# Experts of a mixture layer in blocks of 64 slots, two experts at once in the column halves of the TensorE array

**Profiler page.** How to read it: one execution, slowest core, us unless ns; L and a number is a source line. 1 busy time by engine, 2 the same in 40 slices (tenths; PEclk the granted TensorE clock), 3 DMA queues, 4 the chain that set the end, 5 groups by cost and what they waited for, 6 DMA issues and landing times. The chain is left out here.

```text
span 3132.1 us, 37276 instructions
## 1 busy us (share of the span) xinstructions
PE 2818.6 (90%) x14002; PEld 1882.1 (60%) x14002; DVE 1311.2 (42%) x2807; ACT 747.1 (24%) x1071; POOL 282.9 (9%) x338
## 2 busy tenths in 40 slices
PE   7898999999987998899998898999988698799994
PEld 1487778877754676344442487687656466444442
DVE  0313766666647322311112415657665632311112
ACT  0322222333322112111111323223333222111112
POOL 0000000000101100111101000010110010111101
PEclk9999999999999999999999999999989899899996
DMA  8711121212241123899997421122224123799992
GB/s 281 266 54 54 43 80 58 67 71 86 80 153 40 65 110 117 285 360 363 351 361 255 174 81 55 56 85 83 77 78 165 37 81 119 257 365 355 355 356 94
DMA packets 271151, 506.74 MB, mean 162 GB/s; under 512 B 13904, under 2 KB 157480, under 8 KB 262056
## 3 DMA queue, kind: packets, MB, share of 16 engines
q1 hardware_dynamic: 257192, 454.50, 40.9%
q0 software_dynamic: 13824, 50.34, 4.2%
HBM read 423.53 MB, written 81.26 MB: 161 GB/s over the span
## 5 line engine op out<-in xcount | busy, mean ns | idle before, releaser
L543 PE MATMUL ps<-hhi,whi 128*128 128x512 f32 (+1 forms) x1440 | 451.8, 376 | 15.4 <-DVE hlo L1259 15.3
L837 PE MATMUL ps<-arena 128*128 128x512 f32 x1024 | 447.6, 595 | 6.5 <-DMA arena<-in_expert_w_up 6.5
L543 PE MATMUL ps<-hhi,wlo 128*128 128x512 f32 (+1 forms) x1440 | 423.2, 356 | 0.0
L543 PE MATMUL ps<-hlo,whi 128*128 128x256 f32 (+1 forms) x1248 | 367.3, 357 | 0.0
L837 PEld LDWEIGHTS ps<-arena 128*128 128x128 f32 x1024 | 195.5, 191 | 252.6 <-issue 252.6
L543 PEld LDWEIGHTS ps<-hhi,whi 128*128 128x128 f32 x1440 | 266.2, 192 | 76.5 <-issue 24.4
L543 PEld LDWEIGHTS ps<-hhi,wlo 128*128 128x128 f32 x1440 | 276.3, 192 | 40.8
L1245 DVE TENSOR_TENSOR wlo<-ring,whi 128x1024 fp32r<-128x1024 f32 x120 | 183.9, 1556 | 248.7 <-ACT whi L965 248.7
L543 PEld LDWEIGHTS ps<-hlo,whi 128*128 128x128 f32 x1248 | 240.6, 193 | 29.4
L854 PE MATMUL ps<-arena 128*128 128x512 f32 x512 | 235.8, 603 | 7.6 <-DVE arena L1648 7.6
L1712 POOL TENSOR_TENSOR arena<-arena,kk 128x1024 f32<-128x1024 f32 (+1 forms) x48 | 106.3, 2214 | 1309.7 <-PE ps L646 808.9
(11 more groups left out here) (260 smaller groups left out, 3814.8 us busy)
## 6 DMA issues: line engine op xcount, KB each, us to landing
arena<-in_expert_w_gate SPq DMA_DIRECT2D x64, 1024.0 KB, 5.9
arena<-in_expert_w_up SPq DMA_DIRECT2D x64, 1024.0 KB, 9.2
arena<-in_expert_w_down SPq DMA_DIRECT2D x64, 1024.0 KB, 8.1
ring<-in_w_in SPq DMA_DIRECT2D x30, 2048.0 KB, 8.3
ring<-in_w_mod SPq DMA_DIRECT2D x24, 2048.0 KB, 8.2
yrow<-arena SPq DMA_DIRECT2D x64, 512.0 KB, 8.4
scr<-arena SPq DMA_DIRECT2D x36, 384.0 KB, 2.3
arena<-scr SPq DMA_DIRECT2D x28, 384.0 KB, 4.1
```

Source lines behind the costliest of these rows:

```text
L543: mm = pe.matmul(ps[0:lhsT.shape[1], b, c:c + s1 - s0], lhsT, rhs[:, s0:s1], start=first, stop=last)
L837: mm = pe.matmul(ps[:, 2 + b, :], XT[b][:, k, :], WE[b][:, k * 512:(k + 1) * 512], start=k == 0, stop=k == KD - 1)
```

**Timings so far.**

| what | value |
|---|---|
| median of 3 runs | 3137.19 us (3133.98 to 3148.06) |
| the profiled execution: span from first to last instruction | 3132.1 us |
| TensorE busy | 2818.6 us (90%) |
| VectorE, ScalarE, GpSimd busy | 1311.2, 747.1, 282.9 us |
| moved by DMA | 506.74 MB, mean 162 GB/s |
| mean granted TensorE clock | 0.959 |

**Task.**

```python
D_MODEL = 1024; N_GROUPS = 4; EXPERTS_PER_GROUP = 8; N_EXPERTS = 32
TOP_K = 2; D_EXPERT = 256

def hierarchical_moe(h, wg, bg, we, be, w_gate, w_up, w_down):
    # top-1 group, top-2 experts in it; weights = p_group * softmax(top-2)
    ...
    def expert_block(args):
        xb, e = args
        return (jax.nn.silu(xb @ w_gate[e]) * (xb @ w_up[e])) @ w_down[e]
    # each token: sum over its two experts of weight * expert(token)
```

**Change tried.** BLK becomes 64. Every expert has one first block of 64 slots, block e for expert e, and the blocks beyond are appended behind the 32 first ones (the scan inc starts at 32, and a slot of rank under 64 gets block e12, the expert's own number). Two blocks form a pair again, but a pair is now one tile: XB, XT, hid, hidT and YB exist once, slots 0 to 63 belong to the first expert and 64 to 127 to the second. There is one gather and one store of 128 rows per pair. The products take 64 columns of XT or hidT as the stationary side and write 64 partitions, b = 0 the lower, b = 1 the upper, alternately. Both weight buffers belong to the same pair. Gate and up lie apart in a buffer, so that every transfer has 1024 contiguous elements per partition; the weights come in halves (k 0 to 3, k 4 to 7, down k 0, down k 1), and each half is reloaded when its products are done (gu_mm0, gu_mm1, d_mm0, d_mm1). Both experts of pair 0 are loaded ahead of the router's plan.

The diff, cut to what the prediction speaks of:

```diff
 DE = 256
-BLK = 128
+BLK = 64
 TOPK = 2
-NBMAX = NE + TOPK * TOK // BLK
-NBMAX += NBMAX % 2
+NMORE = TOPK * TOK // BLK
+NBMAX = NE + NMORE
+NPMAX = NBMAX // 2
...
-            def weights(L, i, b, which, e=None):
-                if e is None:
-                    e = sp.value_load(ebi[0:1, bass.ds(2 * i + b, 1)], min_val=0, max_val=NE - 1)
-                w = WE[b]
-                if isinstance(e, int):
-                    sel = slice(e, e + 1)
-                else:
-                    sel = bass.ds(e, 1)
-                if not isinstance(i, int):
-
-                    sp.wait_ge(sem(f"d_mm{L}" if which else f"g_mm{L}"), 2 * i + b - 1)
-                if which == 0:
-                    for n, o in (("expert_w_gate", 0), ("expert_w_up", 256)):
-                        dst = w[:, 0:4096].rearrange("p (k n) -> p k n", k=8)[:, :, o:o + 256]
-                        src = a[n][L].rearrange("e (p k) n -> e p k n", k=8)[sel].rearrange("e p k n -> (e p) k n")
-                        sp.dma_start(dst, src).then_inc(sem(f"wgu{b}_{L}"), 16)
-                else:
-                    src = a["expert_w_down"][L].rearrange("e (p k) n -> e p (k n)", k=2)[sel].rearrange("e p n -> (e p) n")
-                    sp.dma_start(w[:, 4096:6144], src).then_inc(sem(f"wd{b}_{L}"), 16)
+            def weights(L, i, experts):
+
+                for half in range(2):
+                    if not isinstance(i, int) or i:
+                        sp.wait_ge(sem(f"gu_mm{half}_{L}"), i)
+                    for b, sel in enumerate(experts):
+                        for n, o in (("expert_w_gate", 0), ("expert_w_up", 2048)):
+                            src = a[n][L].rearrange("e (p k) n -> e p k n", k=8)[sel][:, :, 4 * half:4 * half + 4, :]
+                            dst = WE[b][:, o + 1024 * half:o + 1024 * half + 1024]
+                            sp.dma_start(dst, src.rearrange("e p k n -> (e p) (k n)")).then_inc(sem(f"wgu{half}_{L}"), 16)
+                for k in range(2):
+                    if not isinstance(i, int) or i:
+                        sp.wait_ge(sem(f"d_mm{k}_{L}"), i)
+                    for b, sel in enumerate(experts):
+                        src = a["expert_w_down"][L].rearrange("e (p k) n -> e p k n", k=2)[sel][:, :, k, :]
+                        dst = WE[b][:, 4096 + 1024 * k:4096 + 1024 * k + 1024]
+                        sp.dma_start(dst, src.rearrange("e p n -> (e p) n")).then_inc(sem(f"wd{k}_{L}"), 16)
+
+            def pair_experts(i):
+
+                return [bass.ds(sp.value_load(ebi[0:1, bass.ds(2 * i + b, 1)], min_val=0, max_val=NE - 1), 1) for b in range(2)]
...
-                for which in range(2):
-                    weights(L, 0, 0, which, 0)
+                sp.dma_start(mc[:, 0:P], a["mc"][:, 0:P]).then_inc(sem("mc_ld"), 16)
+                sp.dma_start(mc[:, P:MCS], a["mc"][:, P + NE * NE:MC]).then_inc(sem("mc_ld"), 16)
+
...
                     for n in range(2):
                         fill((L + 1) * USES + n + 2)
                 with sp.Fori(1, npairs) as i:
-                    for b in range(2):
-                        weights(L, i, b, 0)
-                    for b in range(2):
-                        weights(L, i, b, 1)
-                        stores(i - 1, b, 2 * i + b - 2)
-                for b in range(2):
-                    sp.wait_ge(sem(f"yev_a{L}"), last + b + 1)
-                    sp.wait_ge(sem(f"yev_v{L}"), last + b + 1)
-                    sp.dma_start(yrow[bass.ds((last + b) * BLK, BLK), :], YB[b]).then_inc(sem(f"yst{b}_{L}"), 16)
+                    weights(L, i, pair_experts(i))
+                    stores(i, i * P - P)
+                stores(npairs, npairs * P - P)
                 if L + 1 < DEPTH:
                     vectors(L + 1)
                     modulation_weights(L + 1)
...
-                    mm = pe.matmul(ps[:, 3, 0:2 * NBMAX], OP[:, n, :], OB[:, 1:3, n, :], start=n == 0, stop=n == TOPK * nt - 1)
+                    for b in range(2):
+                        mm = pe.matmul(ps[b * BLK:(b + 1) * BLK, 3, 0:2 * NPMAX], OP[:, n, 0:BLK], OB[:, 1:3, n, b:NBMAX:2],
+                                       start=n == 0, stop=n == TOPK * nt - 1)
                 mm.then_inc(sem("idx_mm"), 1)
...
+                def products(j, more=True):
+
+                    first = isinstance(j, int) and j == 0
+                    pe.wait_ge(sem(f"xt_a{L}"), j + 1)
+                    pe.wait_ge(sem(f"xt_v{L}"), j + 1)
+                    for half in range(2):
+                        pe.wait_ge(sem(f"wgu{half}_{L}"), 64 * j + 64)
+                        for k in range(4 * half, 4 * half + 4):
+                            for b in range(2):
+                                w = WE[b][:, 0:4096].rearrange("p (g k n) -> p g k n", g=2, k=KD)[:, :, k, :]
+                                mm = pe.matmul(ps[b * BLK:(b + 1) * BLK, 2, :].rearrange("p (g n) -> p g n", g=2),
+                                               XT[:, k, b * BLK:(b + 1) * BLK], w, start=k == 0, stop=k == KD - 1)
+                        mm.then_inc(sem(f"gu_mm{half}_{L}"), 1)
+                    if more:
+                        gathered(j + 1)
+                    pe.wait_ge(sem(f"hid{L}"), j + 1)
+                    for k in range(2):
+                        mm = pe.transpose(ps[:, 4, k * P:(k + 1) * P], hid[:, k:DE:2], ident)
+                    mm.then_inc(sem(f"ht_mm{L}"), 1)
+                    pe.wait_ge(sem(f"hidT{L}"), j + 1)
+                    if not first:
+                        pe.wait_ge(sem(f"yev_a{L}"), j)
+                        pe.wait_ge(sem(f"yev_v{L}"), j)
+                    for k in range(2):
+                        pe.wait_ge(sem(f"wd{k}_{L}"), 32 * j + 32)
                         for n in range(2):
-                            for k in range(2):
-                                mm = pe.matmul(ps[:, 5 + n, :], hidT[b][:, k, :],
+                            for b in range(2):
+                                mm = pe.matmul(ps[b * BLK:(b + 1) * BLK, 5 + n, :], hidT[:, k, b * BLK:(b + 1) * BLK],
                                                WE[b][:, 4096 + k * 1024 + n * 512:4096 + k * 1024 + (n + 1) * 512],
                                                start=k == 0, stop=k == 1)
-                        mm.then_inc(sem(f"d_mm{L}"), 1)
-
-                for b in range(2):
-                    gathered(0, b)
-                blocks(0, 16, 1)
+                        mm.then_inc(sem(f"d_mm{k}_{L}"), 1)
+
+                gathered(0)
+                products(0)
                 with pe.Fori(2, npairs) as i:
-                    blocks(2 * i - 2, 16 * i, i)
-                blocks(last, 16 * npairs)
+                    products(i - 1)
+                products(last, False)
...
                 link(dve.tensor_copy(cnt, ps[:, 2, nt * NE:(nt + 1) * NE]))
-                link(dve.memset(nb, 1.0))
                 link(dve.memset(one32, 1.0))
-                for n in range(1, nt):
-                    link(dve.tensor_scalar(bs, cnt, float(n * BLK), None, ALU.is_gt))
-                    link(dve.tensor_tensor(nb, nb, bs, ALU.add))
-                link(dve.tensor_tensor_scan(inc, one32, nb, 0.0, ALU.mult, ALU.add))
+                c3 = r_(1480, NE * (n64 - 1), a=NE)
+                link(dve.tensor_scalar(cnt, cnt, 1.0 / BLK, None, ALU.mult))
+                link(dve.tensor_tensor(c3, cnt.unsqueeze(2).to_broadcast([P, NE, n64 - 1]),
+                                       jrow[:, 1:n64].unsqueeze(1).to_broadcast([P, NE, n64 - 1]), ALU.is_gt))
+                link(dve.tensor_reduce(nb, c3, AX.X, ALU.add))
+                link(dve.tensor_tensor_scan(inc, one32, nb, float(NE), ALU.mult, ALU.add))
                 link(dve.tensor_tensor(bs, inc, nb, ALU.subtract))
 
...
-                    jt = r_(1500, n2 * NE, a=n2)
-                    link(dve.tensor_tensor(jt, jm[:, c0:c0 + n2, :], inc.unsqueeze(1).to_broadcast([P, n2, NE]), ALU.is_ge))
-                    link(dve.tensor_reduce(ebf[:, c0:c0 + n2], jt, AX.X, ALU.add))
+                jt = r_(1480, NMORE * NE, a=NMORE)
+                link(dve.tensor_tensor(jt, jm, inc.unsqueeze(1).to_broadcast([P, NMORE, NE]), ALU.is_ge))
+                link(dve.tensor_reduce(ebf[:, NE:NBMAX], jt, AX.X, ALU.add))
+                link(dve.tensor_copy(ebf[:, 0:NE], jrow[:, 0:NE]))
                 link(dve.tensor_scalar(ebf[:, 0:NBMAX], ebf[:, 0:NBMAX], float(NE - 1), None, ALU.min))
...
-                        pool.indirect_dma_start(
-                            out=XB[b], out_offset=None, in_=hrow,
-                            in_offset=bass.IndirectOffsetOnAxis(ap=idxc[:, b:b + 1].bitcast(U32), axis=0)).then_inc(sem(f"xg{b}_{L}"), 16)
-
-                blocks(0)
+                def gather(j):
+                    if not isinstance(j, int):
+                        pool.wait_ge(sem(f"xt_mm{L}"), j)
+                    pool.tensor_copy(idxc[:], idxs[:, bass.ds(j, 1)]).then_inc(sem(f"idxc{L}"), 1)
```

(59 more changed lines are left out.)

203 lines of the change are left out of this document (75 added, 128 removed).

**Estimate beforehand.** TensorE was taken to bound the kernel before, with the DMA queue full just beneath it. Span 3132.1 - 95.6 (layer 1) - 80.1 (layer 0) = 2956.4 us, plus 5.1 to the median: 2962 us, range 2925 to 3045.

**Effect.** The edit saved 5.7% of the run time.

The changed kernel takes 2959.3 us (median of 4 runs, 2955.8 to 2963.5), the kernel before, on the same chip, 3135.6 us (3133.3 to 3148.1). The ratio is 0.943 [0.941, 0.945]. The forecast was 2962 us, with a range of 2925 to 3045.

The account below looks back on a forecast made before the run.

Parts of the forecast that it names:

- TensorE's halves: Expert products: the two column halves run at the same time, each at full pace, making 12.6 us per pair.
- The DMA becomes the bound: Expert loops: 7.34 MB per pair take 18.4 us at 400 GB/s, more than TensorE's 12.6 us.
- nearer to the long rows: Loop transfers: 400 GB/s chosen between 360 and the 426 of long-row transfers, as no piece is under 4 KB.
- That rival: Loop transfers: the rate stays at 360 GB/s, a memory limit, giving 3026 us; chance 0.20.
- Layer 0: Layer 0's expert loop: 121.1 MB in 302.7 us, ending at 1586.0 instead of 1666.1, saving 80.1 us.
- Layer 1: Layer 1's expert loop: 109.1 MB in 272.7 us, ending at 2973.9 instead of 3069.5, saving 95.6 us.
- the first weights of pair 1 are issued 3.4 us later: Start of layer 1's loop: products start at 2692.5, the first reload is issued at 2695.9.
- The single buffer: Weight reloads in the loops: the queue still holds 11.8 us of transfers when the first half's products are done.
- No wait of the SP queue becomes visible: Loop weight reloads: each buffer part is freed in time; SP issues 13 transfers, 5 us of 18.
- The sum: Whole kernel: 3132.1 less 95.6 and 80.1 gives a span of 2956.4 us; router's VectorE chain taken as 0.
- Exposed loads: Rival for the expert products: each record also pays its weight load, 30 us per pair, 3366 us; chance 0.03.
- The clock: Rival for the expert loops: idle TensorE drops to 1.2 GHz all through, 23.8 us per pair, 3162 us; chance 0.03.

Follow-up runs that it names:

- the second series: The changed kernel, unaltered, measured and profiled again in a second series of runs: 2967.3 us, ratio 0.945 to the kernel before.
- the one that TensorE bounds: The changed kernel with the loop's weight loads left out, every pair using the weights of experts 0 and 1: 2805.1 us (one run).

**Why the prediction was right, and where its steps were off.**

- **TensorE's halves.** The step read from six records at a switch held for 512 columns: sixteen records in 3.65 us, forecast 3.4. The kernel with both experts in one half shows it the other way round. The work of one pair was 13.05 us, forecast 12.6. The Trainium skill's page "TensorEngine Tiling (Array Packing)" (Key Properties) says that different tiles load and multiply in parallel; 3.65 against 7.08 us agrees with it. Of the 5 to 6 us of idle forecast per pair 4.5 are there (25 of 100 us in layer 1's loop), since the first half of the products often runs at the lower clock.
- **The DMA becomes the bound.** Right: without the loads a pair takes 13.05 us, with them 17.8. **Its rate** was taken as 400 GB/s between 360 and 426; it is 412 in layer 0 and mostly 406 to 416 in layer 1 (401 over the same stretch of layer 0 in the second series). The choice "nearer to the long rows" was right in its reason as well: with 1 KB pieces the same loop falls to 367. That rival (3026 us forecast) was right about the rate of short pieces and wrong about the memory: what I read as "full at 355 to 361" was TensorE's demand. (At 358 GB/s the prediction's own sum is 3029, not 3028.) As a limit of one core alone the 358 GB/s of "DMA: Bandwidth & Descriptors" (Bandwidth) in the Trainium skill does not hold here: 412 GB/s stand over 240 us.
- **Layer 0**, forecast 80.1 us, gave 85.9. The higher rate alone accounts for it: 121.1 MB at 412 instead of 400 GB/s are 8.8 us less; a slow first 20 us (369 and 315 GB/s, while SP fills an empty queue) took 3.4 us back. Part of it is luck: in the profiled execution of the second series this loop ends 78.6 us sooner than in the kernel before, not 85.9, at 401 GB/s.
- **Layer 1.** The lead-in is 2.2 us shorter, forecast 1.9. The loop takes 284.9 us, forecast 281.4. The step that failed is the start: "the first weights of pair 1 are issued 3.4 us later". It is 6.1 us (2615.39 to 2621.47), because the first products run mostly at the lower of the two clock levels (granted 0.60 over 2612 to 2622, where 0.50 is 1.2 GHz) after the idle time ahead of them. Timeline, TensorE, the start of layer 1's loop in the changed kernel:

```profile
2612.59 1.97 PE L821 MATMUL ps<-cst,arena 128*128 128x128 f32 x8 [6.12 <-DMA arena<-hrow,idxc]
2615.39 9.32 PE L834 MATMUL ps<-arena 128*64 128x512 f32 x32 [0.83 <-ACT arena L1120]
```

  In between, the higher rate is spent on a stretch of 285 GB/s in the first 10 us and three of 386, 376 and 344 GB/s between 2752 and 2792 us (see the single buffer, next): from the first issue to the last wait for weights it is 269.4 us, forecast 268.8. The tail is 9.3, forecast 9.1. Of the layer's loss of 3.5 us, 2.7 thus lie at the start, and 2.3 of these are the clock (the first sixteen records take 5.90 us instead of 3.65).
- **The single buffer.** "No wait of the SP queue becomes visible" was right for most pairs of the kernel as it is, and short of the point: SP does wait in the loop, 36.7 us of 100 for L834 (below), but the queue holds enough meanwhile in most pairs. What it holds was mis-sized: 4.7 MB or 11.8 us when the first half's products are done. The trace has 1.8 to 2.7 MB of issued bytes not landed at that moment in most pairs, 4.4 to 6.6 us; 1.4 MB of the difference is the 3.4 us that pass between the landing and that moment, which the text had not taken off. So the edge is near: let SP wait for the whole instead of the half, and 2.5 us per pair are lost.

  SP's waits in 2700:2800, the changed kernel: line, releaser, us in total, times, longest.

```profile
SPq L389 <- PE ps L834: 36.7, 10, 7.1
SPq L396 <- PE ps L851: 16.9, 12, 2.2
```

  The edge is also crossed in the changed kernel itself, in pairs where the first half of the products runs at the lower clock all through. Timeline and windows view of one such pair: the products start at 2778.61, SP can issue the reload only 6.4 us later, 1.0 MB is then left, and the rate falls to 238 GB/s.

```profile
2778.61 9.62 PE L834 MATMUL ps<-arena 128*64 128x512 f32 x32 [4.25 <-DMA arena<-in_expert_w_up]
...
2785.00 0.34 SPq L389 DMA_DIRECT2D arena<-in_expert_w_gate  x1
...
2780.00:2782.00 2.00, 2.00 (x6) 0.47 (x4) 0.00 (x0) 0.00 (x0) 0.00 (x0) 0.50 1.05 418
...
2790.00:2792.00 2.00, 1.48 (x8) 0.64 (x10) 0.39 (x2) 0.00 (x0) 0.97 (x1) 1.00 0.91 238
```

  Over the loops of both profiled executions (31 reloads each): where 1.8 MB or more were left, the next 8 us moved 406 to 417 GB/s; where less than 1.3 MB were left, apart from the loops' starts, 282 to 395 (seven pairs). Five of these seven had a first half of over 6 us. Three of them lie in layer 0 of the second series, and the same stretch of that loop shows 401 GB/s for 412:

```profile
1320.00:1560.00 240.00, 186.23 (x764) 64.46 (x762) 27.80 (x52) 20.53 (x39) 17.53 (x39) 0.90 1.02 401
```

  No run was made that holds the clock up, so that the slow first half is the cause is read from this coincidence; it does not explain every slow stretch (369 GB/s followed a pair with 1.6 MB left).
- **The sum.** The forecast left everything between the loops at nothing. It gave back 9.1 us: from the end of layer 0's loop to the issue of the mid-layer's transfers in layer 1 it is 989.1 us instead of 980.0. Three of these stand behind the loop, where L550 waits 8.13 us for the modulation's weights (1604.58; 3.80 us before, at 1687.60); the rest comes in small steps in stages that the change doesn't touch, the largest of 2.6 us between 2598 and 2618 us of the kernel before, around the mid-layer residual. All variants of the changed kernel show 985 to 989 us there, even the one that TensorE bounds (986.1), and the kernel before with long pieces 980.2. So it belongs to the change and not to the faster loop, but which part of it does it stays open; no run was made on it.
- The span was forecast at 2956.4 and is 2961.6 us, 5.2 more: the terms saved 3.9 us more than forecast (179.6 against 175.7), and 9.1 us were given back. The median still came out 2.7 us under the forecast, and that is luck. The forecast added 5.1 us from the profiled execution's span to the median, since the one profiled before was among the fastest; this one is the slowest of its four (2963.5 us), and the median lies 2.3 us under its span. Errors of both signs hide in that small difference, so it proves less than it seems.
- **The other rivals.** Exposed loads: none seen. The clock: granted 0.90 to 0.94 in the loops, lower only in the first half's products (mostly 5.0 to 5.4 us instead of 3.65), which the queue covers in most pairs. The rival had asked whether a slow TensorE becomes the bound; what it costs here is a late reload, at the start of each loop and in the pairs above.

**What to carry to other kernels.**

When an engine with 99% is relieved, ask what the next resource can give, not what it shows: its rate while it was second was only the demand put on it. A test with less work for it (here the same bytes in longer pieces, whose share fell from 1.00 to 0.93 at an unchanged rate) tells the two apart before the change is made. And a single buffer is enough if each piece is freed by the product that used it, as long as the queue holds more microseconds of transfers than pass until the next piece comes free, counted with the products at the lower clock.

**What the runs showed of the hardware.**

- Two f32 streams of 512 columns in the two column halves run at the same time if the program alternates between them: 3.65 us for sixteen records, against 7.08 in one half. In runs of eight to one half they take 5.42 us, in runs of four 3.70.
- A DMA share near 1.00 says nothing of the rate: it stood at 0.99 with 359 GB/s while the queue ran nearly dry in every pair, at 1.03 with 412, at 1.06 with 367 in 1 KB pieces, and at 0.93 with 354 where long pieces met a slower demand.
- One core alone keeps 412 GB/s over 240 us of reads and writes in pieces of 4 KB (401 in the second series). The Trainium skill's page "Perfetto Trace Analysis" (Roofline) puts the ceiling of a single active core at the 16 DMA engines, about 435 GB/s. The rates here stay under that; no run shows the ceiling itself.
- When less than 1.3 MB of issued transfers was left in the queue (3 us at 412 GB/s), the next 8 us moved 282 to 395 GB/s; with 1.8 MB or more left, 406 to 417.
